# Float32 weighted sums for the stick-breaking stage, two heads side by side in TensorE's columns

## The diff under test

The values and the turned weights stay in float32 as single tensors (`v_all`, `wT`); ScalarE only copies them out of PSUM, and the subtractions on VectorE are gone. The turned weights have six buffers in place of two. The weighted sums of a pair's four heads are issued together, one unit into the next pair; a head takes 64 of the array's 128 columns, and heads 2c and 2c+1 alternate between the two column halves, so the result lies in one PSUM bank, already laid out for the gating, without halves to be added. Gating of the stick output moves ahead of `log_decay(1)` in VectorE's queue.

```diff
-                    last = nc.scalar.activation(v_both[:, 0, :, :, 0, :], va_ps[:, :, 0:HW].rearrange("p i (h d) -> p i h d", d=DH),
-                                                ACT.Copy)
+                    last = nc.scalar.activation(v_all[:, 0], va_ps[:, :, 0:HW].rearrange("p i (h d) -> p i h d", d=DH), ACT.Copy)
...
-        wT = [at(f"wT_{part}", [P, 2, 2, TILES, P], (61 + 4 * n) * KB, F32R) for n, part in enumerate(("hi", "lo"))]
+        wT = at("wT", [P, TURNED, 2, TILES, P], 57 * KB)
...
-        ob = bank[:, 6:8, :].rearrange("p b (h t) -> p (b h) t", t=OWN)
+        ob = bank[:, 6, :].rearrange("p (c t) -> p c t", t=OWN)
...
-            sp.wait_ge(av_done, NUNIT)
+            sp.wait_ge(av_done, NPAIR)
...
             def round_values(j):
                 act.wait_ge(v_ready, j)
                 if j >= 2:
-                    act.wait_ge(av_done, SB_H * (j - 1))
-                nc.scalar.activation(v_both[:, j % 2, :, :, 0, :], v_ps.rearrange("p (i h d) -> p i h d", i=2, d=DH),
-                                     ACT.Copy).then_inc(v_rounded, 1)
+                    act.wait_ge(av_done, j - 1)
+                nc.scalar.activation(v_all[:, j % 2], v_ps.rearrange("p (i h d) -> p i h d", i=2, d=DH), ACT.Copy).then_inc(v_taken, 1)
...
-            def round_wT(n):
+            def copy_wT(n):
                 act.wait_ge(w_turned, n + 1)
-                if n >= 2:
-                    act.wait_ge(av_done, n - 1)
-                hi, _, turned = turned_words(n)
-                nc.scalar.activation(hi, turned, ACT.Copy).then_inc(wt_rounded, 1)
+                if n >= TURNED:
+                    act.wait_ge(av_done, (n - TURNED) // SB_H + 1)
+                words, turned = turned_words(n)
+                nc.scalar.activation(words, turned, ACT.Copy).then_inc(wt_copied, 1)
...
-            def split_values(j):
-                dve.wait_ge(v_rounded, j)
-                nc.vector.tensor_tensor(v_both[:, j % 2, :, :, 1, :], v_ps.rearrange("p (i h d) -> p i h d", i=2, d=DH),
-                                        v_both[:, j % 2, :, :, 0, :].bitcast(F32), ALU.subtract).then_inc(v_taken, 1)
...
-            def split_wT(n):
-                dve.wait_ge(wt_rounded, n + 1)
-                hi, lo, turned = turned_words(n)
-                nc.vector.tensor_tensor(lo, turned, hi.bitcast(F32), ALU.subtract).then_inc(wt_done, 1)
...
-            def add_stick(first, end):
-                for h in range(first, end):
-                    dve.wait_ge(stick_copied, h + 1)
-                    rows = head_rows(h)
-                    nc.vector.tensor_tensor(stick_sum[rows, h // 2, :], ob[DH:2 * DH, h, :], stick_sum[rows, h // 2, :], ALU.add
-                                            ).then_inc(stick_added, 1)
-
             def gate_stick():
                 view = gate[:, :, GLA_H:GLA_H + 2, :].rearrange("p s c t -> p c s t")
-                dve.wait_ge(stick_added, SB_H)
-                nc.vector.tensor_tensor(view, stick_sum.rearrange("p c (s t) -> p c s t", s=TILES), view, ALU.mult
+                dve.wait_ge(av_done, NPAIR)
+                nc.vector.tensor_tensor(view, ob.rearrange("p c (s t) -> p c s t", s=TILES), view, ALU.mult
                                         ).then_inc(stick_gated, 1)
...
-            add_stick(0, 2)
+            gate_stick()
             log_decay(1)
             decay_keys(0)
-            add_stick(2, SB_H)
             split_kd(0)
             dve.wait_ge(v1_ready, 1)
             nc.vector.tensor_copy(gv[:, :, 2 * P:4 * P], v1_ps).then_inc(v1_taken, 1)
-            gate_stick()
...
-                    pe.wait_ge(wt_done, n)
+                    pe.wait_ge(wt_copied, n)
...
-            def weighted_sum(n):
-                j, h = divmod(n, SB_H)
-                if h == 0 and j:
+            def weighted_sums(j):
+                if j:
                     pe.wait_ge(v_taken, j)
-                pe.wait_ge(wt_done, n + 1)
-                for i in range(2):
-                    tiles = [at * P for at, block_ in enumerate(turned_blocks(n)) if block_[0] == i]
-                    for part in range(2):
-                        last = nc.tensor.matmul(ob[:, h, OWN - len(tiles) * P:OWN], v_both[:, j % 2, i, h, :, :].rearrange("p b d -> p (b d)"),
-                                                turned_words(n)[part][:, tiles[0]:tiles[-1] + P],
-                                                start=(n < SB_H and h % 2 == 0 and i == 0 and part == 0),
-                                                stop=(j == NPAIR - 1 and h % 2 == 1 and i == 1 and part == 1),
-                                                skip_group_check=True)
+                pe.wait_ge(wt_copied, SB_H * (j + 1))
+                for c in range(2):
+                    for i in range(2):
+                        for half in range(2):
+                            n = SB_H * j + 2 * c + half
+                            tiles = [at * P for at, block_ in enumerate(turned_blocks(n)) if block_[0] == i]
+                            last = nc.tensor.matmul(ob[half * DH:(half + 1) * DH, c, OWN - len(tiles) * P:OWN],
+                                                    v_all[:, j % 2, i, 2 * c + half, :], turned_words(n)[0][:, tiles[0]:tiles[-1] + P],
+                                                    start=(j == 0 and c == 0 and i == 0), stop=(j == NPAIR - 1 and c == 1 and i == 1),
+                                                    skip_group_check=True)
                 last.then_inc(av_done, 1)
...
-                    if p == 0 and i and k % 2 == 0:
-                        pe.wait_ge(*((wt_done, NUNIT), (mem_gated, 1), (stick_added, 2), (stick_added, SB_H))[k // 2])
+                    if p == 0 and i and k in (0, 2, 4):
+                        pe.wait_ge(*((wt_copied, NUNIT), (mem_gated, 1), (stick_gated, 1))[k // 2])
...
-                if n:
-                    weighted_sum(n - 1)
+                if h == 0 and j:
+                    weighted_sums(j - 1)
...
-            weighted_sum(NUNIT - 2)
...
-            weighted_sum(NUNIT - 1)
+            weighted_sums(NPAIR - 1)
```

More of the change, by code:

```diff
@@ L70, in scale_memory, with project_own @@
                                    inverse[:, s, :].rearrange("p (h a) -> p h a", a=1).to_broadcast([P, MEM_H, DH]), ALU.mult)
-def project_own(nc, pre_loaded, ins, ident, later, ones, x_hi, x_lo, x_raw, wk, wvka, q_both, k_both, k_lo, v_both, gate, gv, qs, att, kd,
+def project_own(nc, pre_loaded, ins, ident, later, ones, x_hi, x_lo, x_raw, wk, wvka, q_both, k_both, k_lo, v_all, gate, gv, qs, att, kd,
                 end_decay, mem_out, inverse, o_sb, state, k_all, all_banks, late_ps):
@@ L83, in project_own @@
     ACT_TAKES = ["sv", "mq", "sq", "km", "sk"]
-    DVE_TAKES = ["gk", "sv", "gq", "mq", "sq", "km", "vm", "sk", "gv0"]
+    DVE_TAKES = ["gk", "gq", "mq", "sq", "km", "vm", "sk", "gv0"]
     LANDS = {"gq": (2, None), "mq": (0, "chunk 1"), "sq": (1, "chunk 3"), "mem": (2, "gq"), "km": (0, "mq"), "vm": (1, "sq"),
@@ L97, in project_own @@
         store = sb("store", [P, 2, 2 * D], F32R)
+        km_words = sb("km_words", [P, 2, 2 * OWN], F32R)
         ga_own = sb("ga_own", [P, TILES, RANK])
@@ L113, in project_own @@
         mq_pad = [k[:, 1] for k in (k_both, k_lo)]
-        km = [v_both[:, 1].rearrange("p i h b d -> p (i h b d)")[:, part * 2 * OWN:(part + 1) * 2 * OWN].rearrange("p (a t) -> p a t", a=2)
-              for part in range(2)]
+        km = [km_words[:, part].rearrange("p (a t) -> p a t", a=2) for part in range(2)]
         vm = state[:, :, :, :].rearrange("p s a d -> p s (a d)")
@@ L174, in unit_taken @@
         def unit_taken(name):
+            if name == "sv":
+                return act_taken, ACT_TAKES.index(name) + 1
             return taken, DVE_TAKES.index(name) + 1
@@ L404, in take @@
             def take(name):
-                acc = None if name == "sv" else of_unit(name)
+                acc = of_unit(name)
                 if name in ACT_TAKES:
@@ L409, in take @@
                     dve.wait_ge(*unit_ready(name))
[L410 to L413, removed]
+                if name == "sq":
                     for (rows, heads), (others, _) in zip(HEAD_ROWS, HEAD_ROWS[::-1]):
@@ L505, in _ @@
             take("gk")
-            take("sv")
             split_item("mq")
@@ L730, in subtract_references, with after_own @@
                                    ALU.subtract)
-def after_own(nc, loaded, ins, out, out_stored, ident, later, ones, x_hi, x_lo, x_raw, wk, wvka, q_both, k_both, k_lo, v_both, gate, gv, qs,
+def after_own(nc, loaded, ins, out, out_stored, ident, later, ones, x_hi, x_lo, x_raw, wk, wvka, q_both, k_both, k_lo, v_all, gate, gv, qs,
               att, kd_own, end_decay, mem_out, inverse, o_sb, state, k_all, ga_all, bank, late_ps, base):
@@ L743, in after_own @@
     NUNIT = NPAIR * SB_H
-    SIG, PROD, RS = 2, 3, 2
+    SIG, PROD, RS, TURNED = 2, 3, 2, 6
     NG = len(GATE_COLS)
@@ L825, in after_own @@
```

(26 more changed lines are left out.)

## The computation

```python
z = jnp.einsum('bhqd,bhkd->bhqk', qblk, k_g)
mask = key_pos[None, :] < q_pos[:, None]
lsn = jax.nn.log_sigmoid(-z)
...
w = jnp.exp(jnp.where(mask, z + lsn + rest, -jnp.inf))
return jnp.einsum('bhqk,bhkd->bhqd', w, v_g)
```

## Baseline

| what | value |
|---|---|
| time, median of 3 runs | 372.37 us |
| time of the profiled execution | 370.2 us |
| its span, slowest core (all cores 367.8 to 368.5) | 368.5 us |
| TensorE matmuls, busy | 351.5 us, 95% |
| VectorE, busy | 282.6 us, 77% |
| ScalarE, busy | 209.4 us, 57% |
| GpSimd, busy | 63.7 us, 17% |
| chain that ended last, share of PE | 59% (DVE 10%, ACT 4%, DMA 2%) |
| L1341, VectorE, lower words of the turned weights | x32, 21.5 us, 673 ns each |
| L1062, ScalarE, upper words of the turned weights | x32, 18.7 us, 585 ns each |
| L1360, VectorE, adding the halves | x4, 1.7 us, 427 ns each |
| L1669, TensorE, weighted sums (both words) | x128 |

### Its profile

The page is one execution under the profiler, slowest core; times in us unless marked ns, Lnnn a source line. Parts: engine busy times, 40 slices in busy tenths (PEclk is TensorE's granted clock), DMA queues, the critical chain, the costliest instruction groups (busy, mean ns, idle before and its releaser), DMA issues.

```text
span 368.5 us, 7059 instructions; the slowest of 8 cores (367.8 to 368.5 us)
## 1 busy us (share of the span) xinstructions
PE 351.5 (95%) x2826; PEld 342.2 (93%) x2826; DVE 282.6 (77%) x506; ACT 209.4 (57%) x394; POOL 63.7 (17%) x67
## 2 busy tenths in 40 slices
PE   3899999999999999999999999999999999999991
PEld 3899999989999999999999999999998999898881
DVE  2759999876977767777677777968997987886556
ACT  3577697664455444454444545456598879681301
POOL 8601000022000000000000005517541433100002
PEclk9999999999999999999999999999999999999997
DMA  7979333321030210302103011423399397920003
GB/s 187 325 256 263 122 117 114 116 76 52 4 114 2 61 55 2 116 0 57 60 2 116 1 53 62 148 84 114 117 287 283 115 289 240 285 103 2 0 0 115
DMA packets 6958, 41.56 MB, mean 113 GB/s; under 512 B 892, under 2 KB 1294, under 8 KB 2574
## 3 DMA queue, kind: packets, MB, share of 16 engines
q1 hardware_dynamic: 6350, 40.06, 35.0%
q10 hardware_dynamic: 576, 1.05, 0.7%
HBM read 40.06 MB, written 1.05 MB: 112 GB/s over the span
## 4 chain that ended last, share of the span: by engine, by line
PE 59%; DVE 10%; ACT 4%; DMA 2%; issue 1%; DVEq 0%; ACTq 0%
PE bank L1635 37%; PE bank L1820 5%; PE bank L1669 4%; PE bank L1658 3%; PE bank L1754 3%; DMA x_raw<-in_x_pre 2%; PE bank L1649 2%; PE bank L1650 2%; DVE x_lo L1408 1%; PE bank L1778 1%; ACT x_hi L1156 1%; DVE bank L1397 1%; DVE x_lo L1512 1%; DVE prod L1321 1%; DVE keep L1380 1%
## 5 line engine op out<-in xcount | busy, mean ns | idle before, releaser
L1635 PE MATMUL bank<-wvka_hi,x_hi 128*128 128x272 f32 (+1 forms) x224 | 65.2, 291 | 0.0
L1635 PE MATMUL bank<-wvka_hi,x_lo 128*128 128x272 f32 (+1 forms) x224 | 64.0, 286 | 0.0
L1635 PE MATMUL bank<-wvka_lo,x_hi 128*128 128x272 f32 (+1 forms) x224 | 63.8, 285 | 0.0
L1341 DVE TENSOR_TENSOR wT_lo<-bank,wT_hi 128x512 fp32r<-128x512 f32 (+1 forms) x32 | 21.5, 673 | 31.8 <-ACT wT_hi L1062 31.6
L1031 ACT ACTIVATE keep<-bank 128x512 f32<-128x512 f32 x28 | 16.8, 599 | 50.2 <-PE bank L1650 50.2
L1635 PEld LDWEIGHTS bank<-wvka_hi,x_lo 128*128 128x128 f32 x224 | 42.3, 189 | 0.0
L1635 PEld LDWEIGHTS bank<-wvka_hi,x_hi 128*128 128x128 f32 x224 | 42.3, 189 | 0.0
L1635 PEld LDWEIGHTS bank<-wvka_lo,x_hi 128*128 128x128 f32 x224 | 42.3, 189 | 0.0
L1062 ACT ACTIVATE wT_hi<-bank 128x512 fp32r<-128x512 f32 (+1 forms) x32 | 18.7, 585 | 35.6 <-PE bank L1658 35.5
L1325 DVE TENSOR_TENSOR_SCAN prod<-keep,carry 128x256 f32<-128x256 f32 x56 | 38.8, 734 | 0.0
L1635 PE MATMUL bank<-x_hi,wk_hi 128*128 128x256 f32 x128 | 36.8, 287 | 0.0
(11 more groups left out here) (314 smaller groups left out, 1105.4 us busy)
## 6 DMA issues: line engine op xcount, KB each, us to landing
x_raw<-in_xT SPq DMA_DIRECT2D x7, 1024.0 KB, 5.6
x_raw<-in_x_pre SPq DMA_DIRECT2D x7, 1024.0 KB, 5.9
x_raw<-in_w_gate SPq DMA_DIRECT2D x4, 1024.0 KB, 5.3
wo_raw<-in_w_out SPq DMA_DIRECT2D x4, 1024.0 KB, 9.1
x_raw<-in_w_gv SPq DMA_DIRECT2D x3, 1024.0 KB, 5.4
x_raw<-in_w_own SPq DMA_DIRECT2D x2, 1024.0 KB, 12.9
x_raw<-in_w_mem SPq DMA_DIRECT2D x2, 1024.0 KB, 6.7
x_raw<-in_first SPq DMA_DIRECT2D x4, 392.0 KB, 7.4
```

Of the source, the lines that this page charges most:

```text
L1341: nc.vector.tensor_tensor(lo, turned, hi.bitcast(F32), ALU.subtract).then_inc(wt_done, 1)
L1635: last = nc.tensor.matmul(out, a, b, start=start, stop=stop)
```

## Timing with the edit

New time over old: 1.0107, so slower.

The kernel took 375.68 us (median of 4 runs, 375.25 to 376.39) against 372.37 us before: a ratio of 1.0107, with a 95% interval of 1.0092 to 1.0121. It is slower by about 1%, within the 2% that the forecast calls no change, but outside the range of 368.4 to 373.4 us. By the ratio the loss is 4.0 us, by the two medians 3.3 us. All ratios here leave out disturbed executions, which stand in some medians (one of four runs of the kernel in two groups, four of ten of the last experiment); where the two disagree, the ratio counts.

The account below looks back on a forecast made before the run. The prediction took TensorE to bound the kernel between 80 and 280 us. About 0.8 us gained on TensorE and 0.4 us near the end made 1.2 us, so 371.2 us was likeliest, with a range of 368.4 to 373.4 us.

Parts of the forecast that it names:

- The rate: Weighted sums: half-width float32 matmuls of 256 columns cost 0.222 us each, from 0.111 us for 128 in the state product.
- TensorE gains about 0.8 us: Weighted sums on TensorE: 32 units at 0.47 us, 15.0 us before, against 64 matmuls, 14.2 us after.
- TensorE is busy throughout here: Between 80 and 280 us TensorE bounds the kernel, busy 20.00 of 20.00 us in the stretches shown.
- the rival of 385.5 us: Column halves don't overlap: 64 matmuls at 0.44 us are 28.2 us, 13 us more; slower by over 2% given 0.08.
- VectorE's relief: From 80 to 280 us, subtractions, splits and adding of halves leaving VectorE and ScalarE are worth little, as TensorE bounds.
- the 0.4 us that the prediction put down to VectorE and the gating near the end: From 260 to 285 us, less VectorE work may return 0.5 us, the earlier gating takes some back; 0.4 counted.

Follow-up runs that it names:

- the kernel in two groups: Changed kernel with sums one unit later, each pair's sums cut into two groups of four (15 groups for 8): 375.98 us, ratio 1.0098 to the kernel before.
- the last experiment: Changed kernel with full-width groups (even heads' weights for both heads) and the sums one unit later: 371.52 us, ratio 0.9965 to the kernel before.
- the run with the end filled: Changed kernel with sums one unit later, and the last pair's sums of heads 0 and 1 ahead of turning the memory output: 373.11 us, ratio 1.0037.

## Review

### Why the prediction was wrong

1.2 us less were forecast, and the change made the kernel slower: by 4.0 us by the ratio of 1.0107, by 3.3 us by the medians. The stick stage, from its first score to the first outer product behind it, took 202.9 us in place of 199.1 us, and nothing is lost outside it. **The main cause** is two costs of how the sums are issued, each 2.6 us to 3.0 us in the stick stage, which together outweigh what the change saves.

**1. Going to 64-column tiles and back costs 0.33 to 0.37 us a group, and the sum had it at nothing.** The prediction took 0.111 us per half-width matmul from the middle of the state product, doubled it for 256 columns, and counted 64 x 0.222 = 14.2 us. The rate was right: inside a group of eight matmuls (16 records) two records, one in each column half, start every 0.216 us, 1.72 us for the group where 1.78 were counted. That four of the 64 matmuls have 128 columns and not 256 matters little, as it takes about 0.2 us off either side. What failed is the step "TensorE gains about 0.8 us": it priced the inside of the block and not its borders. At each border the weight load starts together with its matmul and not 0.12 us ahead of it, so a group holds TensorE for 2.07 us in place of 1.72. With the sums made in full-width tiles at the same place, in as much time between the borders, and half of the weights left out for it, the kernel took 373.2 us instead of 375.7, and 3.0 us less in the stage (eight groups, 0.37 us each). Cutting the half-width groups in two, seven more, cost 2.3 us in the stage (0.33 each), with no wait for another engine. The Trainium skill, page "TensorEngine Tiling (Array Packing)", section "Key Properties", says that changing the tiling mode, and not just the tile, drains TensorE. The traces agree as far as they can show it: on either side of a group the first weight load no longer runs 0.12 us ahead of its matmul. The trace of the kernel before already showed it, at the borders of the very block that the rate was taken from. Its weight loads, in order of time (in brackets, idle time before):

```profile
331.87 1.73 PEld L1778 LDWEIGHTS bank<-k_all,x_raw 128*64 128x64 f32 x32 [0.35 <-issue]
...
335.95 0.19 PEld L1820 LDWEIGHTS bank<-wk_hi,x_hi 128*128 128x128 f32 x1 [0.17 <-issue]
```

The weight loads sit idle for 0.35 us at the entry and 0.17 us at the exit of this block, where inside it they follow each other without a gap. That kernel has one such block; after the change there are eight more.

**2. The place of the sums mattered, and the prediction moved them for nothing.** It held that TensorE is busy throughout here (20.00 of 20.00 us), and added up instructions. But it was busy because each hand-off to the other engines was covered by just enough work. Behind a pair's key products, the keys need 3.5 us through ScalarE and VectorE before the next pair's scores can start. One weighted sum of 0.47 us stood in that span, with 0.22 us to spare; with the sums gathered ahead of it, one unit earlier, that span had a gap of 0.19 us in five pairs. Another of 0.94 us arose near the end, where TensorE waits for VectorE's last gate, which stands behind a VectorE subtraction of 3.28 us that starts just after one on GpSimd. Moving the groups one unit later, past the key products, removed all six waits and took 2.0 us off the kernel (375.7 to 373.7 us; 2.3 us by the ratios) and 2.7 us off the stage, of which the five waits make 2.1 us and the end 0.6 us. In reverse, the kernel before with only one sum of a pair moved away from that place went from 372.1 to 374.2 us, with the same five waits. Each costs 0.41 to 0.44 us, more than twice its idle time.

**3. What was right.** Neighbours in the two column halves do overlap: the rival of 385.5 us, with 0.44 us for each of 64 matmuls, did not come. VectorE's relief was rightly taken as worth little: it lost 32.4 us of work, and with both costs removed (full-width groups, one unit later) the stage is only 1.8 us shorter than before (197.3 against 199.1 us). Of these, eight groups at 1.72 us in place of 32 sums at 0.47 us explain about 1.3 us. The remaining 0.5 us is near the 0.4 us that the prediction put down to VectorE and the gating near the end, but it had no row for that term, and no run isolates it.

The parts close: place 2.7 us plus width 2.9 us less 1.8 us of gain is 3.8 us, which is what the stage lost. That is more than bookkeeping, since either cost came out the same, within 0.1 us, with the other present and with it removed.

### What to carry to other kernels

On a saturated TensorE, a rate read inside a block of narrower tiles has to be completed with its borders: look at whether the weight load before the first and after the last matmul still runs ahead, count the changes of width, and gather narrow matmuls into few groups, or keep full width. Before work is moved in an engine's queue, find for each hand-off how much time it has to spare in the place that the work leaves; a fraction of a microsecond there repeats in each round. And when a change moves and reshapes the same work, run the four combinations: here they showed two separate costs that the two totals alone would have given as one.

### What the runs showed of the hardware

- A change from 128-column to 64-column tiles and back cost 0.37 us a group with eight matmuls of 256 columns between (eight groups made full-width, 3.0 us less in the stage) and 0.33 us with four (seven groups more, 2.3 us more), at a granted clock of 1.00. The ninth group in the run with the end filled cost 0.25 us.
- Full-width float32 matmuls between float32r ones cost nothing beside their own time: 1.72 us for four of 256 columns.
- Two float32 matmuls of 64 and 256 columns, side by side in the two halves, took 0.43 us together, as much as one full-width float32 matmul of 256 columns.
- A VectorE subtraction of 128x1024 took 3.15 to 3.28 us where it started 0.2 to 0.3 us behind a GpSimd subtraction of that size, and 1.23 us where it started about 1 us ahead of it.
- A wait with 0.19 us of idle time on TensorE took 0.41 to 0.44 us from the kernel's stage.
